# Where the pieces of a top-16 search stand among the row dots of an expert layer

## The chip, the cores and the metric

The kernel runs on one core of a Trainium2 chip. The metric is the device time of one execution in microseconds, as the median of several runs. Lower is better.

## What is computed

One transformer block on 256 tokens of width 2048: a normalised input projection, two attentions (a compressed/selected/windowed one and one with forget gates), a gated merge, an output projection, then an expert layer and a final norm. The change touches the expert layer alone. Cut to what matters:

```python
def peer(x, w_query, sub_keys_1, sub_keys_2, expert_down, expert_up):   # xt: 256 x 2048
    q = (xt @ w_query).reshape(T, 8, 256)
    s1 = einsum('thd,hkd->thk', q[..., :128], sub_keys_1)    # 128 scores a head
    s2 = einsum('thd,hkd->thk', q[..., 128:], sub_keys_2)
    v1, i1 = top_k(s1, 16);  v2, i2 = top_k(s2, 16)
    cand = (v1[..., :, None] + v2[..., None, :])             # 16 x 16 sums
    top_s, pos = top_k(cand, 16)
    eidx = take_along_axis(i1 * 128 + i2, pos)               # 16 experts a head
    g = softmax(top_s)
    a = gelu(einsum('cd,ced->ce', xi, expert_down[eidx]))    # dots with gathered rows
    return einsum('ce,ced->cd', a * g, expert_up[eidx])
```

## The kernel before, in words

Five engines run hand-ordered instruction lists: PE (matmuls), DVE (vector), ACT (scalar), POOL (which issues the gathers) and SP (which issues the plain loads). Nothing reorders them: each list is what the code writes, and an engine that waits holds up all that stands behind it in its list.

**Rows and dots.** Tokens lie on the 128 partitions, in two halves. Slot t of the first half (t = 0 to 127) is the t-th chosen expert of each token; t = 128 to 191 are 64 slots of the second half, packed so that they are filled. For each t, POOL gathers 128 table rows of 2048 floats, 1.0486 MB, into a ring buffer ("row t"), and DVE multiplies and sums it against the token vectors (`dot(t)`, line 2391). From t = 9 to 120 every third row (`PE_SLOTS`) goes to PE instead, which turns it and multiplies it (lines 1109 and 705), ACT copying the turned pieces out; DVE then reads the diagonal seven rows later (`diag_dot`, line 2417). A buffer is gathered into again once its dot is done, and a PE buffer once the turns of the PE row four places earlier are done. PE starts a row's products only after the diagonal of the row two places before it.

**Pairs of heads.** The search is done for pairs k of heads, 0 to 3 for the first half and 4 to 7 for the second. A pair has three pieces on DVE: the lists (`top_lists`, top 16 of two score lists, for each of the two heads), the sums (`top_sums`, top 16 of the sums) and the end (`topk_end`, which finds the expert numbers; for the last pair it also writes the `key_q` tables). ACT then takes the exponentials (`soft_pairs`), and DVE divides by their sum (`topk_weights`). The pieces stand between groups of eight rows, where `TOPK_PARTS` and `between` put them: up to 9 us of them behind one row.

**The query stage** comes just before. PE multiplies four blocks of the query weights, DVE making the low halves of the weights (`lo_piece`, line 2007), and the first eight dots stand between those. The last copy of a query block (`evac(NBLK - 1)`, line 2036) ends the stage on DVE. Behind it come the weights of pair 0 and a few small tables (lines 2642 to 2651).

**Behind the first half.** After dot 127 DVE makes the first half's expert weights (`weights_0`). With them ACT and PE build a table of weights in blocks (lines 1812 to 1830), at a pace that ACT sets. From the eighth block on PE also makes a regrouped copy of the token vectors, which DVE copies out from row 138 on (`x_sets_out`, line 2398). Then the rest of the dots, and the long last stage that streams the 128 MB table `peer_expert_up`.

Of the kernel before, what the change touches and what calls it, by code (L numbers as in the profile page):

```python
# [25 lines left out]
ALU = mybir.AluOpType  # L26
ACT = mybir.ActivationFunctionType
AX_X = mybir.AxisListType.X
# [98 lines left out]
GS = 8  # L127
# [17 lines left out]
WARM = 2  # L145
SCORES_1_AT = 45
NUM0_AT = 57
TOPK_PARTS = {(1, 1): 0, (1, 2): 1}
TOPK_PARTS.update({(2 + j // 3, j % 3): 2 + j * 14 // 18 for j in range(18)})
TOPK_PARTS[7, 2] = 16  # L150
SOFT_LAST_AT = 4
LATE_AT = (42, 50, 58, 66, 74, 82)
LATE_FREE = (0, 0, 0, 0, 16, 32)
# [22 lines left out]
def build(nc, x, norm_mix_gain, w_in, nsa_gate_bias, fox_forget_bias, merge_gate_bias, k_cmp_pos, k_cmp_w1,  # L176
          k_cmp_w2, v_cmp_pos, v_cmp_w1, v_cmp_w2, w_up_nsa, w_up_fox, w_out, norm_ffn_gain, peer_w_query,
          peer_sub_keys_1, peer_sub_keys_2, peer_expert_down, peer_expert_up, norm_final_gain, consts, out):
    with ExitStack() as ctx:
# [31 lines left out]
        def const(name, parts=P):  # L211
            lo, hi = CT[name]
            return ct[0:parts, lo:hi]
# [1271 lines left out]
        def _(act):  # L1485
# [364 lines left out]
            soft_pairs([0])  # L1850
            for r in range(4):
                row_out(r)
            soft_at = {k: TOPK_PARTS[k, 2] for k in range(1, 8)}
            for n_, t in enumerate(PE_SLOTS):
                for k in [k for k in soft_at if GS * soft_at[k] + GS <= t]:
                    soft_pairs([k])
                    del soft_at[k]
                if t == NUM0_AT:
                    lists_out()
                if t == X0_AT:  # L1860
                    for q in range(4):
                        x_groups_out(q)
                for q in range(4):
                    row_out(round_of(n_, q), 4 * n_ + q)
# [80 lines left out]
        def _(dve):  # L1945
# [4 lines left out]
            def seq(ins):  # L1950
                ins.then_inc(dve_seq, 1)
                n[0] += 1

            def settle():

                dve.wait_ge(dve_seq, n[0])
# [47 lines left out]
            def lo_piece(b, p):  # L2004

                dve.wait_ge(hi_done, b * 4 + (p + 1))
                tt(w_lo[:, p % 2], raw[:, p], f32(w_hi[:, p % 2]), ALU.subtract).then_inc(lo_done, 1)  # L2007

            def evac(b):

                dve.wait_ge(piece_used, 4 * (b + 1))
                bank = psum[:, bank_of(b) + 1, :]
                two = bank.rearrange("p (c t) -> p c t", t=SEQ)
                if b < 2:
                    dst = qn[:, 1, 4 * b:4 * b + 4, :].rearrange("p h d -> p (h d)")
                elif b == 2:
                    dst, bank = kvcT[:, 1], two
                elif b < 5:
                    dst = kvsw[:, 1, b - 3].rearrange("p h d -> p (h d)")
                elif b < 9:  # L2020
                    dst, bank = qkfT[:, 4 * (b - 5) + 2:4 * (b - 5) + 4, :], two
                elif b < 11:
                    dst = vf[:, 1, 512 * (b - 9):512 * (b - 9) + 512]
                elif b < QRY0:
                    c = b - OUT0
                    if c == 0:
                        dve.wait_ge(xres_loaded, 16)
                    for half in range(HALVES):
                        o = xres[:, half, 512 * c:512 * c + 512]
                        ins = tt(o, psum[:, bank_of(b) + half, :], o, ALU.add)  # L2030
                    ins.then_inc(dveA, 1)
                    return
                else:
                    c = b - QRY0
                    dst, bank = qT[:, 4 * c + 2:4 * c + 4, :], two
                V.tensor_copy(dst, bank).then_inc(dveA, 1)
# [363 lines left out]
            def dot(t):  # L2400

                d, half, slot = ring_at(t), t // SLOTS, t % SLOTS
                dve.wait_ge(down_in[down_slot[d]], 16 * down_turn[d])
                if t == SLOTS:
                    dve.wait_ge(rT_done, X0_ROUND + 4)
                if t == SLOTS + QSLOTS:
                    dve.wait_ge(x_out, 4)
                row_dot(down_rows[down_slot[d]], xn[:, 0, :] if half == 0 else x_b[slot // QSLOTS][:],
                        dots[:, half, slot:slot + 1]).then_inc(down_used, 1)
# [10 lines left out]
            lo_x(KC, None, 2)  # L2420
            lo_x(KC, None, 3)
            lo_piece(QRY0, 2)
            V.tensor_copy(iota16, const("iota").unsqueeze(2).to_broadcast([P, TOPK, 2 * TOPK]))
            lo_piece(QRY0, 3)

# [33 lines left out]
            lo_piece(NBLK - 1, 3)  # L2459
            dot(6)  # L2460
            dot(7)
            evac(NBLK - 1)
            topk_weights(1, 0, 0, 2)


            def gelu_inner(a, g1, g2):

# [153 lines left out]
                dve.wait_ge(x2_done, 1)  # L2621
                ts(xn[:, 1, OUT_COLS[1]], xres[:, 1, OUT_COLS[1]], rstd[:, i:i + 1], None, ALU.mult).then_inc(y_done, 1)

            def between(G):

                for (k, part), at_ in TOPK_PARTS.items():
                    if at_ + 2 == G and part == 2 and k < 7:
                        topk_weights(k + 1, k // 4, 2 * (k % 4), 2 * (k % 4) + 2)
                for (k, part), at_ in TOPK_PARTS.items():
                    if at_ != G:  # L2630
                        continue
                    half, h = k // 4, 2 * (k % 4)
                    if part == 0:
                        dve.wait_ge(ks_ps, 5 if half == 0 else 6)
                        top_lists(half, h)
                        top_lists(half, h + 1)
                    elif part == 1:
                        top_sums(half, h, h + 2)
                    else:
                        topk_end(half, h, h + 2)  # L2640

            V.tensor_copy(ident_r[:], ident)
            fours = ident.rearrange("p (g t) -> p g t", g=4)
            seq(V.tensor_reduce(quad[:], fours, AX_X, ALU.add))
            seq(tt(sel[:], fours[:, 0], fours[:, 1], ALU.add))
            for g in (2, 3):
                settle()
                seq(tt(sel[:], sel[:], fours[:, g], ALU.add))
            settle()
            V.tensor_copy(sel_r[:], sel[:])  # L2650
            ts(iota_neg[:], iota128[:], -1.0, None, ALU.mult).then_inc(tables_done, 1)
            for G in range(NG):
                for q in range(8 if G == 0 else 0, GS):
                    if G == SPREAD_G and q == 2:
                        dve.wait_ge(numT_done, 1)
                        dve.wait_ge(wT_done, 1)
                    t = GS * G + q
                    if t not in PE_SLOTS:
                        dot(t)
                    if t - DIAG_BEHIND in PE_SLOTS:  # L2660
                        diag_dot(PE_SLOTS.index(t - DIAG_BEHIND))
                    if t in range(X1_DOT, X1_DOT + 16, 2):
                        x_sets_out((t - X1_DOT) // 2)
                    if t == SLOTS + QSLOTS:
                        quad_inner(0)
                    if t == SLOTS + QSLOTS + GS:
                        quad_outer(0)
                between(G)
                if G == SLOTS // GS - 1:
                    weights_0()  # L2670
                if G == NG - 4:
                    topk_weights(8, 1, 6, 8)
# [59 lines left out]
```

## Time and profile before

| | us |
|---|---|
| median of 3 runs | 1940.72 |
| lowest and highest | 1938.71, 1943.75 |
| the profiled execution | 1938.48 |
| its span, first to last instruction | 1936.7 |
| DVE busy in the span | 1480.8 |
| PE busy in the span | 1811.2 |

The profiled execution lies 2.24 us under the median. The query stage ends at about 819 us of the span, the rows of the first half at 1112, those of the second at 1274; the rest is the last stage. A timeline row gives the start of an instruction (or of several merged ones), its duration, engine, line, operation and operands, and in brackets the engine's idle time before it with what ended that. Times of starts are from the span's start.

### The profile page before, as it was taken

What the parts mean: (1) busy time and instruction counts of PE and PEld (TensorE: products, weight loads), DVE (VectorE), ACT (ScalarE), POOL (GpSimd) and SP (SyncE); (2) the same over time, 40 slices, a digit from 0 to 9 for tenths busy, and PEclk for the clock granted to TensorE, in tenths of its full rate; (3) what the DMA queues carried; (4) which work ended last, traced back from release to release, by engine and by line L of the source; (5) the groups of instructions that cost most, each with busy time, mean ns of one, the idle gap of its engine ahead of it and who ended that gap; (6) DMA issues with size and microseconds to landing.
All of it is one profiled execution on the core that took longest, in us unless ns stands there. A gap on an engine that the chain in (4) does not pass through costs nothing.

```text
span 1936.7 us, 26533 instructions
## 1 busy us (share of the span) xinstructions
PE 1811.2 (94%) x10535; PEld 1497.9 (77%) x10535; DVE 1480.8 (76%) x2071; ACT 858.4 (44%) x1262; POOL 557.5 (29%) x369
## 2 busy tenths in 40 slices
PE   8999999999999989989998877679999999999997
PEld 7979987888899879978887744467677776677665
DVE  5454447544456557899999999999899989899888
ACT  4343336444443453332333399854344433444344
POOL 1302300000000001356566668742332114222211
PEclk9999999999999999999999999989999999999999
DMA  7864550365556746899999999999999999999996
GB/s 263 290 232 153 174 174 23 109 196 184 185 193 218 241 152 232 326 410 426 413 425 426 426 413 415 398 365 416 426 427 427 428 428 427 427 427 427 427 426 235
DMA packets 144725, 620.26 MB, mean 320 GB/s; under 512 B 9680, under 2 KB 24288, under 8 KB 86512
## 3 DMA queue, kind: packets, MB, share of 16 engines
q0 software_dynamic: 46352, 336.11, 41.8%
q1 hardware_dynamic: 95760, 280.05, 38.9%
q10 hardware_dynamic: 2512, 2.75, 0.4%
q8 instruction: 64, 1.05, 0.2%
q14 instruction: 37, 0.30, 0.0%
HBM read 616.77 MB, written 2.10 MB: 320 GB/s over the span
## 4 chain that ended last, share of the span: by engine, by line
PE 52%; DMA 18%; DVE 18%; issue 7%; ACT 3%; POOL 2%; DVEq 0%; ACTq 0%; POOLq 0%
PE psum L705 50%; DMA late_rows<-in_peer_expert_down_dram,eidx 10%; DVE down_rows L2391 8%; DMA u_raw<-in_peer_expert_up_dram 6%; DVE late_sum L2549 2%; DMA down_rows<-in_peer_expert_down_dram,eidx 2%; POOL down_rows L1423 2%; DVE u_lo L2528 1%; PE psum L1109 1%; POOL pe_rows L1423 0%; PE psum L723 0%; ACT oh L1822 0%; ACT w_hi L1524 0%; DVE c_b L2558 0%; ACT u_hi L1876 0%
## 5 line engine op out<-in xcount | busy, mean ns | idle before, releaser
L2007 DVE TENSOR_TENSOR w_lo<-raw,w_hi 128x2048 fp32r<-128x2048 f32 x124 | 286.1, 2307 | 329.2 <-ACT w_hi L1524 329.0
L1423 POOL DMA_INDIRECT down_rows<-in_peer_expert_down_dram,eidx x155 | 273.4, 1764 | 619.8 <-DVE eidx L2352 516.8
L1524 ACT CAST w_hi<-raw 128x2048 fp32r<-128x2048 f32 x124 | 236.8, 1910 | 394.4 <-PE psum L705 391.0
L705 PE MATMUL psum<-act_both,w_hi 128*128 128x256 f32 (+1 forms) x1664 | 387.1, 318 | 0.0
L1876 ACT CAST u_hi<-u_raw 128x2048 fp32r<-128x2048 f32 x112 | 214.3, 1914 | 357.7 <-DMA u_raw<-in_peer_expert_up_dram 352.3
L705 PE MATMUL psum<-act_both,w_lo 128*128 128x256 f32 x1088 | 305.0, 280 | 0.0
L705 PEld LDWEIGHTS psum<-act_both,w_hi 128*128 128x128 f32 x1664 | 276.0, 191 | 23.3 <-issue 0.6
L2528 DVE TENSOR_TENSOR u_lo<-u_raw,u_hi 128x2048 fp32r<-128x2048 f32 x112 | 258.2, 2305 | 0.0
L2391 DVE CUSTOM_DVE_ANT_0 down_rows<-down_rows,xn 128x2048 f32<-128x2048 f32 x91 | 205.9, 2288 | 8.7 <-DMA down_rows<-in_peer_expert_down_dram,eidx 8.1
L705 PEld LDWEIGHTS psum<-act_both,w_lo 128*128 128x128 f32 x1088 | 206.9, 190 | 0.0
L705 PE MATMUL psum<-w_hi,act_both 128*128 128x512 f32 x640 | 201.8, 393 | 0.2 <-DVE w_lo L2007 0.2
L705 PE MATMUL psum<-u_hi,c_hi 128*128 128x512 f32 x448 | 185.2, 413 | 10.7 <-DVE c_b L2558 7.8
L705 PE MATMUL psum<-xT,rT 128*128 128x128 f32 x1216 | 164.1, 284 | 21.2 <-DVE dots L2417 13.1
L705 PE MATMUL psum<-u_hi,c_lo 128*128 128x512 f32 x448 | 175.6, 392 | 0.0
L705 PEld LDWEIGHTS psum<-xT,rT 128*128 128x128 f32 x1216 | 150.3, 196 | 30.1 <-ACT rT L1843 17.7
L1843 ACT COPY rT<-psum 128x512 f32<-128x512 f32 x152 | 86.3, 588 | 187.1 <-PE psum L1109 180.5
L1423 POOL DMA_INDIRECT late_rows<-in_peer_expert_up_dram,eidx x64 | 90.3, 1411 | 246.0 <-DVE late_sum L2549 210.0
L2391 DVE CUSTOM_DVE_ANT_0 late_rows<-late_rows,xn 128x2048 f32<-128x2048 f32 x63 | 144.1, 2289 | 17.3 <-DMA late_rows<-in_peer_expert_down_dram,eidx 16.2
L2549 DVE SCALAR_TENSOR_TENSOR late_sum<-late_rows,gw,late_sum 128x2048 f32<-128x2048 f32 x62 | 145.4, 2345 | 2.0 <-DMA late_rows<-in_peer_expert_up_dram,eidx 0.8
L2391 DVE CUSTOM_DVE_ANT_0 down_rows<-down_rows,x_b 128x2048 f32<-128x2048 f32 x64 | 143.3, 2287 | 2.5 <-DMA down_rows<-in_peer_expert_down_dram,eidx 1.7
L1423 POOL DMA_INDIRECT late_rows<-in_peer_expert_down_dram,eidx x63 | 77.8, 1234 | 219.8 <-DVE keep L2391 184.8
L705 PEld LDWEIGHTS psum<-w_hi,act_both 128*128 128x128 f32 x640 | 121.0, 189 | 25.9 <-DVE w_lo L2007 0.6
(352 smaller groups left out, 3032.7 us busy)
## 6 DMA issues: line engine op xcount, KB each, us to landing
u_raw<-in_peer_expert_up_dram SPq DMA_DIRECT2D x128, 1024.0 KB
raw<-in_w_in_dram SPq DMA_DIRECT2D x76, 1024.0 KB, 5.0
raw<-in_w_out_dram SPq DMA_DIRECT2D x16, 1024.0 KB, 4.9
raw<-in_peer_w_query_dram SPq DMA_DIRECT2D x16, 1024.0 KB, 5.1
raw<-in_w_up_nsa_dram SPq DMA_DIRECT2D x8, 1024.0 KB, 5.1
raw<-in_w_up_fox_dram SPq DMA_DIRECT2D x8, 1024.0 KB, 5.0
cmp_w<-in_k_cmp_w_dram SPq DMA_DIRECT2D x4, 1024.0 KB, 10.6
cmp_w<-in_v_cmp_w_dram SPq DMA_DIRECT2D x4, 1024.0 KB, 10.7
```

The costliest lines, as they stand in the source:

```text
L705: return nc.tensor.matmul(*a, skip_group_check=True, **k)
L1109: ins = nc.tensor.transpose(psum[:, r % 2, k * P:(k + 1) * P], src[:, (k0 + k) * P:(k0 + k + 1) * P], ident)
L1423: nc.gpsimd.indirect_dma_start(rows[:], None, table, bass.IndirectOffsetOnAxis(ap=eidx[:, half, slot:slot + 1], axis=0)).then_inc(landed, 16)
L1524: nc.scalar.copy(w_hi[:, p % 2], raw[:, p]).then_inc(hi_done, 1)
L1843: nc.scalar.copy(dst.rearrange("p k t -> p (k t)"), psum[:, r % 2, :]).then_inc(rT_done, 1)
L1876: nc.scalar.copy(u_hi[:, m % 2, :], u_raw[i % 4][:]).then_inc(u_hi_done, 1)
L2007: tt(w_lo[:, p % 2], raw[:, p], f32(w_hi[:, p % 2]), ALU.subtract).then_inc(lo_done, 1)
L2391: return V.tensor_tensor_reduce(out=rows[:], in0=rows[:], in1=x_, scale=1.0, scalar=0.0, op0=ALU.mult, op1=ALU.add, accum_out=out)
L2528: tt(u_lo[i % 4][:], u_raw[i % 4][:], f32(u_hi[:, m % 2, :]), ALU.subtract).then_inc(u_lo_done, 1)
L2549: ins = stt(late_sum[:], late_rows[r][:], w, late_sum[:], ALU.mult, ALU.add)
```

## The change

The table `TOPK_PARTS`, in groups of eight rows, gives way to `TOPK_AT`, in single rows. The two list pieces of a pair become separate entries, and for pairs 2 to 7 the four entries (lists, lists, sums, end) stand some 4.6 rows apart, from row 19 on. In rows (a piece stands behind the row that is named): pair 1 has its sums at 10 and its end at 14; pair 2 stands at 19, 23, 28 and 32; pair 6 has its sums at 101 and its end at 106; pair 7 stands at 111, 115, 120 and 124. Before, with groups as rows: pair 1 at 7 and 15, pair 6 with both its sums and its end at 103, pair 7 with lists at 111, sums at 119 and its end at 135. The weights follow an end by 16 rows. ACT's exponentials of a pair stand before the first PE row behind its end. Dot 8 stands ahead of the last query copy, the weights of pair 0 move behind row 16, and the small tables move into the first query block.

```diff
-TOPK_PARTS = {(1, 1): 0, (1, 2): 1}
-TOPK_PARTS.update({(2 + j // 3, j % 3): 2 + j * 14 // 18 for j in range(18)})
-TOPK_PARTS[7, 2] = 16
+LISTS, SUMS, END = "lists", "sums", "end"
+TOPK_AT = {(1, SUMS): 10, (1, END): 14}
+TOPK_AT.update({u: 19 + 23 * j // 5 for j, u in enumerate(
+    (k, *part) for k in range(2, 8) for part in ((LISTS, 0), (LISTS, 1), (SUMS,), (END,)))})
+FIRST_DOTS = 9
...
-            soft_at = {k: TOPK_PARTS[k, 2] for k in range(1, 8)}
+            soft_at = {k: TOPK_AT[k, END] for k in range(1, 8)}
             for n_, t in enumerate(PE_SLOTS):
-                for k in [k for k in soft_at if GS * soft_at[k] + GS <= t]:
+                for k in [k for k in soft_at if soft_at[k] < t]:
...
             lo_piece(QRY0, 2)
+            V.tensor_copy(ident_r[:], ident)
+            fours = ident.rearrange("p (g t) -> p g t", g=4)
+            seq(V.tensor_reduce(quad[:], fours, AX_X, ALU.add))
+            seq(tt(sel[:], fours[:, 0], fours[:, 1], ALU.add))
+            for g in (2, 3):
+                settle()
+                seq(tt(sel[:], sel[:], fours[:, g], ALU.add))
+            settle()
+            V.tensor_copy(sel_r[:], sel[:])
+            ts(iota_neg[:], iota128[:], -1.0, None, ALU.mult).then_inc(tables_done, 1)
...
             dot(7)
+            dot(8)
             evac(NBLK - 1)
-            topk_weights(1, 0, 0, 2)
...
-            def between(G):
-
-                for (k, part), at_ in TOPK_PARTS.items():
-                    if at_ + 2 == G and part == 2 and k < 7:
-                        topk_weights(k + 1, k // 4, 2 * (k % 4), 2 * (k % 4) + 2)
...
+            def behind_dot(t):
+
+                if t == 2 * GS:
+                    topk_weights(1, 0, 0, 2)
+                for (k, *part), at_ in TOPK_AT.items():
+                    half, h = k // 4, 2 * (k % 4)
+                    if part[0] == END and at_ + 2 * GS == t and k < 7:
+                        topk_weights(k + 1, half, h, h + 2)
+                    if at_ != t:
                         continue
...
+                    if part[0] == LISTS:
+                        dve.wait_ge(ks_ps, k + 2 if half == 0 else 6)
+                        top_lists(half, h + part[1])
+                    elif part[0] == SUMS:
                         top_sums(half, h, h + 2)
                     else:
                         topk_end(half, h, h + 2)
...
             for G in range(NG):
-                for q in range(8 if G == 0 else 0, GS):
+                for q in range(GS):
...
-                between(G)
+                    behind_dot(t)
```

What this does to DVE's list is plainest at two places. The first is DVE at the end of the query stage. `down_rows` are the ring buffers, `qT` takes the last query copy, `small<-gw` begins the weights of pair 0, `ident_r` to `iota_neg` are the small tables and `cand<-val` begins the sums of pair 1. Before:

```order
L2391 ISA down_rows_102,dots<-down_rows_102,xn 128x2048
L2391 ISA dots 128x1
L2036 COPY qT<-psum 128x512
L2368 TENSOR_REDUCE small<-gw_122 128x2
L2370 RECIPROCAL small<-small 128x2
L2372 TENSOR_TENSOR gw_122<-gw_122,small 128x32
L2642 CAST ident_r<-ct 128x128
L2644 TENSOR_REDUCE quad<-ct 128x4
L2645 TENSOR_TENSOR sel<-ct 128x32
L2648 TENSOR_TENSOR sel<-sel,ct 128x32 x2
L2650 CAST sel_r<-sel 128x32
L2651 TENSOR_SCALAR iota_neg<-iota_146 128x128
```

The same place in the changed kernel, from dot 7 to the sums of pair 1:

```order
L2393 ISA down_rows_102,dots<-down_rows_102,xn 128x2048
L2393 ISA dots 128x1
L2393 ISA down_rows_111,dots<-down_rows_111,xn 128x2048
L2393 ISA dots 128x1
L2038 COPY qT<-psum 128x512
L2393 ISA down_rows_103,dots<-down_rows_103,xn 128x2048
L2393 ISA dots 128x1
L2298 TENSOR_TENSOR cand<-val 128x2x64
```

Dot 8 (`down_rows_111`) has moved ahead of the copy, and dot 10 (`down_rows_103`) stands right behind it, where the weights, the tables and the sums stood.

The second place is DVE around dot 127, the last one of the first half (it and dot 126 before it, in `down_rows_102` and `down_rows_109`); `pabf<-dots` begins `weights_0`, and `key_q` ends the end of pair 7. Before:

```order
L2391 ISA down_rows_107,dots<-down_rows_107,xn 128x2048
L2391 ISA dots 128x1
L2391 ISA down_rows_109,dots<-down_rows_109,xn 128x2048
L2391 ISA dots 128x1
L2391 ISA down_rows_102,dots<-down_rows_102,xn 128x2048
L2391 ISA dots 128x1
L2417 ISA diag,dots<-psum,ct 128x128
L2417 ISA dots 128x1
L2468 TENSOR_TENSOR pabf<-dots 128x128
```

Now:

```order
L2352 SCALAR_TENSOR_TENSOR eidf<-key_176 128x32
L2354 CAST eidx<-eidf 128x32
L2361 TENSOR_TENSOR key_q_137<-key_176,quad 128x128 x2
L2361 TENSOR_TENSOR key_q_138<-key_176,quad 128x128 x2
L2393 ISA down_rows_107,dots<-down_rows_107,xn 128x2048
L2393 ISA dots 128x1
L2393 ISA down_rows_109,dots<-down_rows_109,xn 128x2048
L2393 ISA dots 128x1
L2393 ISA down_rows_102,dots<-down_rows_102,xn 128x2048
L2393 ISA dots 128x1
L2419 ISA diag,dots<-psum,ct 128x128
L2419 ISA dots 128x1
```

The end of pair 7, which stood behind dot 135, now stands behind dot 124, three dots ahead of dot 127 and of `weights_0`.

## Rows read from the trace of the kernel before

**Rows 1.** The page's transfer rate, GB/s in 40 slices of 48.4 us

```profile
GB/s 263 290 232 153 174 174 23 109 196 184 185 193 218 241 152 232 326 410 426 413 425 426 426 413 415 398 365 416 426 427 427 428 428 427 427 427 427 427 426 235
```

**Rows 2.** Stretches: length, busy us by engine, PEclk, DMA share, GB/s

```profile
840.00:860.00 20.00, 15.00 (x112) 14.06 (x110) 19.59 (x45) 4.96 (x10) 10.57 (x7) 0.91 0.99 390
940.00:960.00 20.00, 18.84 (x158) 17.64 (x157) 18.80 (x44) 7.14 (x13) 13.67 (x9) 1.00 0.99 393
1160.00:1180.00 20.00, 16.50 (x82) 9.66 (x80) 20.00 (x21) 19.65 (x38) 17.56 (x9) 1.00 0.99 394
```

**Rows 3.** Timeline of DVE, last query copy to dot 8

```profile
819.24 0.69 DVE L2036 COPY qT<-psum 128x512 f32<-128x512 f32 x1 [1.96 <-PE psum L705]
821.40 0.19 DVE L2368 TENSOR_REDUCE small<-gw 128x2 f32<-128x32 f32 x1 [1.47 <-ACT gw L1756]
...
822.05 0.23 DVE L2642 CAST ident_r<-ct 128x128 fp32r<-128x128 f32 x1
...
823.28 0.45 DVE L2296 TENSOR_TENSOR cand<-val 128x128 f32<-128x128 f32 x2
...
826.48 2.29 DVE L2391 CUSTOM_DVE_ANT_0 down_rows<-down_rows,xn 128x2048 f32<-128x2048 f32 x1
```

**Rows 4.** Timeline of DVE: room in the first query block for the tables

```profile
738.09 2.29 DVE L2007 TENSOR_TENSOR w_lo<-raw,w_hi 128x2048 fp32r<-128x2048 f32 x1 [3.17 <-ACT w_hi L1524]
```

**Rows 5.** Timelines of PE and POOL: who waits for late diagonals

```profile
845.29 1.61 PE L705 MATMUL psum<-xT,rT 128*128 128x128 f32 x8 [4.47 <-DVE dots L2417]
...
850.10 2.70 POOL L1423 DMA_INDIRECT pe_rows<-in_peer_expert_down_dram,eidx  x1 [7.83 <-PE psum L1109]
...
942.30 1.49 POOL L1423 DMA_INDIRECT pe_rows<-in_peer_expert_down_dram,eidx  x1 [5.49 <-PE psum L1109]
```

**Rows 6.** Timeline of DVE: starts of pieces and of what follows them

```profile
807.56 0.49 DVE L2268 MAX8 val<-psum 128x8 f32<-128x128 f32 x2
...
810.57 2.29 DVE L2007 TENSOR_TENSOR w_lo<-raw,w_hi 128x2048 fp32r<-128x2048 f32 x1
...
837.55 0.19 DVE L2310 TENSOR_TENSOR gw<-top 128x32 f32<-128x32 f32 x1
...
842.64 2.29 DVE L2391 CUSTOM_DVE_ANT_0 down_rows<-down_rows,xn 128x2048 f32<-128x2048 f32 x1
...
844.85 0.29 DVE L2417 CUSTOM_DVE_ANT_0 diag<-psum,ct 128x128 f32<-128x128 f32 x1
...
845.06 2.29 DVE L2391 CUSTOM_DVE_ANT_0 down_rows<-down_rows,xn 128x2048 f32<-128x2048 f32 x1
...
1131.83 0.19 DVE L2310 TENSOR_TENSOR gw<-top 128x32 f32<-128x32 f32 x1
...
1137.75 2.29 DVE L2391 CUSTOM_DVE_ANT_0 down_rows<-down_rows,x_b 128x2048 f32<-128x2048 f32 x1
```

**Rows 7.** Timeline of DVE: its wait for row 103

```profile
1049.55 2.29 DVE L2391 CUSTOM_DVE_ANT_0 down_rows<-down_rows,xn 128x2048 f32<-128x2048 f32 x1 [1.40 <-DMA down_rows<-in_peer_expert_down_dram,eidx]
```

**Rows 8.** Timeline of DVE: dot 127, its diagonal, dot 128, first `x_b` copy

```profile
1109.73 2.29 DVE L2391 CUSTOM_DVE_ANT_0 down_rows<-down_rows,xn 128x2048 f32<-128x2048 f32 x1
...
1111.95 0.29 DVE L2417 CUSTOM_DVE_ANT_0 diag<-psum,ct 128x128 f32<-128x128 f32 x1
...
1114.14 2.28 DVE L2391 CUSTOM_DVE_ANT_0 down_rows<-down_rows,x_b 128x2048 f32<-128x2048 f32 x1
...
1146.64 0.69 DVE L2398 COPY x_b<-psum 128x512 f32<-128x512 f32 x1 [2.18 <-PE psum L705]
```

**Rows 9.** PE and ACT at the first table blocks; one stretch, columns as rows 2

```profile
1114.36 0.45 PE L1168 MATMUL psum<-ct,gw 128*128 128x128 f32 x1 [3.79 <-DVE gw L2479]
...
1118.71 0.59 ACT L1830 COPY W_a<-psum 128x512 f32<-128x512 f32 x1 [1.06 <-PE psum L705]
1120.48 1.02 ACT L1812 ACTIVATE oh<-psum 128x1024 f32<-128x1024 f32 x1 [1.18 <-PE psum L705]
...
1112.00:1122.00 10.00, 5.82 (x22) 5.21 (x23) 9.42 (x16) 5.82 (x14) 6.46 (x5) 0.50 1.01 426
```

More of the change, by code:

```diff
@@ L2622, in final_1 @@
                 ts(xn[:, 1, OUT_COLS[1]], xres[:, 1, OUT_COLS[1]], rstd[:, i:i + 1], None, ALU.mult).then_inc(y_done, 1)
-            def between(G):
-                for (k, part), at_ in TOPK_PARTS.items():
-                    if at_ + 2 == G and part == 2 and k < 7:
-                        topk_weights(k + 1, k // 4, 2 * (k % 4), 2 * (k % 4) + 2)
-                for (k, part), at_ in TOPK_PARTS.items():
-                    if at_ != G:
-                        continue
[L2632 to L2637, printed above, removed]
+            def behind_dot(t):
[6 more added lines that the diff above has]
+                    if at_ != t:
+                        continue
+                    if part[0] == LISTS:
+                        dve.wait_ge(ks_ps, k + 2 if half == 0 else 6)
+                        top_lists(half, h + part[1])
+                    elif part[0] == SUMS:
                         top_sums(half, h, h + 2)
@@ L2640, in between @@
                         topk_end(half, h, h + 2)
[L2642 to L2651, printed above, removed]
             for G in range(NG):
-                for q in range(8 if G == 0 else 0, GS):
+                for q in range(GS):
                     if G == SPREAD_G and q == 2:
@@ L2657, in _ @@
                     t = GS * G + q
+                    if t < FIRST_DOTS:
+                        continue
                     if t not in PE_SLOTS:
```

## The prediction, made before the changed kernel ran

> **What bounds the kernel now.** I read the page's slices first. From slice 17 (about 823 us) nearly to the end the transfers run at 410 to 428 GB/s [rows 1], so a row of 1.0486 MB takes 2.46 us at 426 GB/s, and from there time can only be gained where the rate falls below that. So I went through the stretch of the dots in windows of 20 us. Two windows of the first half fall short, 840 to 860 at 390 GB/s and 940 to 960 at 393 [rows 2]: 20 x 36/426 = 1.69 us and 20 x 33/426 = 1.55 us of transfer time lost, 3.2 us together. Third, the timeline of DVE. It is hardly ever idle from 820 to 1112, but it does wait for row 103 (1.40 us, until 1049.55 [rows 7]): there the transfers are the bound and DVE has caught up with them. Fourth, what happens behind the first half. Dot 127 and its diagonal (1109.73, 1111.95) release the weights, ACT and PE then build table blocks back to back, and DVE runs ahead to row 138, where it waits 2.18 us for PE's first regrouped copy, until 1146.64 [rows 8]. From there DVE is the bound: 20.00 of 20 us busy from 1160 to 1180, with the transfers down to 394 GB/s for lack of free buffers [rows 2]. So the chain is: rows of the first half, dot 127, weights, eight blocks on ACT (1146.64 - 1111.95 = 34.7 us), the copies, the second half's dots, the last stage, which runs at the transfers' rate. A shift of dot 127 should reach the end whole; a shift of anything between dot 128 and row 138 should not.
>
> **The early part: dot 8, weights, tables.** DVE ends dot 7 at 819.24 - 1.96 = 817.28, waits 1.96 us for PE's last query block and 1.47 us for the exponentials, spends 0.65 us on weights and 1.23 us on tables and 3.20 us on the sums of pair 1 before dot 8 at 826.48 [rows 3]. Now dot 8 fills the first wait, the second is gone (the weights follow row 16), and the tables stand in the first query block, where DVE idles 3.17 us ahead of the next low half [rows 4]: 1.23 us fits, so that costs nothing; were the idle time not there, PE's query block would wait the 1.23 us. The copy moves from 819.24 to 817.28 + 2.21 = 819.49, 0.25 us that only PE's wait for the first gathered PE row sees. Then four dots at 2.21, the sums at 3.20 and the end at 5.09 (842.64 - 837.55) [rows 6] put dot 16 at 820.1 + 8.84 + 8.29 = 837.2 instead of 842.64, 5.4 us earlier with 0.65 of it still owed.
>
> **The first gap goes.** PE sits 4.47 us until the diagonal behind dot 16 is read, and POOL 7.83 us behind it before it may refill that PE buffer at 850.10 [rows 5]; this is the gap of 840 to 860. With the diagonal 5.4 us earlier POOL's wait is 2.4 us and the queue does not run dry: 1.69 us regained.
>
> **The second gap goes.** At 942.30 POOL has waited 5.49 us for PE [rows 5], which still drags the early delay and was held again by the 9 us of pieces that stood behind row 47. PE is now at least the 4.47 us earlier, and no piece is longer than 5.1 us: 1.55 us regained. At worst it stays. So rows arrive 3.2 us earlier from 960 on (bounds: 0, if POOL is held elsewhere, and about 4.2, if every stretch ran at its best rate).
>
> **The steady part.** A pair costs DVE two lists at 3.0 (810.57 - 807.56), 3.20, 5.09 and 0.65, or 14.9 us [rows 3, 6]; 18.4 rows between pairs cost 12.3 dots at 2.21 and 6.1 diagonals at 0.21, or 28.4. That is 43.3 us against 18.4 x 2.46 = 45.3 us of transfers. DVE gains 2 us a pair, so it is at the transfers' heels. Stepping row by row from dot 8 with these prices I find no slack left to the arriving row at 64, 82, 97, 106 and 115. Here smaller pieces bring nothing by themselves: DVE cannot pass the rows.
>
> **The last pair, the term that decides.** Its end, 5.92 us with the tables that it writes (1137.75 - 1131.83 [rows 6]), stood behind dot 135, where DVE had 2.18 us to spare even so [rows 8]. It was free there. Now it stands behind dot 124, in front of dot 127. From dot 115 on DVE carries 10 dots (22.1), 4 diagonals (0.85), one list (3.0), the sums (3.2), weights (0.65) and this end (5.92) to dot 127: 35.7 us, for 12 rows that take 29.5. Row 115 arrives at 1049.55 + 29.5 - 3.2 = 1075.9, so dot 127 starts at 1111.6 instead of 1109.73, 1.9 us later. (The same count for the kernel before, from dot 103 with 18 dots, 8 diagonals, two weights, two sums, two lists and one end, gives 1049.55 + 39.8 + 1.7 + 18.8 = 1109.85 against 1109.73 seen.) Without regained gaps it is +5.1, with 4.2 regained +0.9.
>
> **Behind it.** DVE reaches row 138 after 2.2 + 11 x 2.21 = 26.5 us and waits 34.7 - 26.5 = 8.2 us there, the 2.18 and the 5.92 of before in one: the moved work becomes a wait. Transfers idle more, but behind row 139 DVE is the bound with the same work, so the 1.9 us stay. ACT's exponentials of the last pair stand in the fourth block, now long ready: no change. The other exponentials move by a PE row or less, ahead of a diagonal that PE waits for anyway: nothing.
>
> **Sum.** The profiled execution took 1938.48 us, 2.24 under the median: 1938.48 + 1.9 = 1940.4, or 1940.72 + 1.9 = 1942.6 as a median.
>
> **The rivals.** (a) The end is hidden after all, and only the gaps count: 1940.72 - 3.2 = 1937.5. It needs DVE to wait for rows between 124 and 127; before, it did not wait there even without the end, so I hold it unlikely. (b) Slower: no gap closes, because PE or POOL is held by something else (PE is 18.8 of 20 us busy [rows 2]), and the end is paid in full: +5.1, 1945.8. The point is DVE's wait at row 115: if rows arrive there no earlier than before, this decides. (c) PE idles longer before the weights: it finishes the last PE row earlier and the weights come later. Already a wait of 3.79 us leaves it at a granted clock of 0.50, 1.2 GHz, from 1112 to 1122, and ACT waits 1.06 and 1.18 us for slow blocks [rows 9]. If two more blocks run at that level it costs another 2.2 us: 1944.8. The Trainium skill, TensorE: Matmul & The Clock Gate, section What's actually happening, has the half clock as the default that only activity lifts; the trace agrees at 1112 (0.50 behind a wait), and by that rule alone a longer wait ahead of the blocks would rather lengthen than shorten the slow stretch, which would make (c) the forecast. No row shows a longer wait here, so I keep it as a rival. (d) It does not do what it says: dot 127 does not move, because DVE's early gain and the end cancel: 1940.7.
>
> **How the numbers follow.** Forecast (+0.9 to +3.5) 0.45; (c) 0.14; (b) and beyond 0.17; (a) 0.14; (d) 0.10. The range reaches down to (a), 1937.0, and up past (b) to 1947.0. A difference of 0.3%, 5.8 us, is about what a measurement can tell from none. Faster by that (under 1934.9) needs more than all the lost transfer time: 0.04. Slower by that (over 1946.5) needs (b) together with (c): 0.13. The rest, 0.83, is no difference.
>
> **What would show it.** Right: the last query copy without a wait ahead of it; POOL's longest wait for PE near 850 under 4 us and both poor windows at 420 GB/s or more; DVE without slack but waiting for rows now and then up to row 115; dot 127 starting 1 to 3 us later than 1109.73; a wait of about 8 us before the first `x_b` copy, which starts near 1148.5; everything behind shifted alike. Wrong: dot 127 before 1109, or the copy's start and the end of the span moving by different amounts, or a wait for lists, exponentials or tables that was not there.

## The result, and the profile after

The changed kernel takes 1944.02 us (median of 18 runs, 1940.25 to 1949.17) against 1940.61 for the kernel before measured beside it (18 runs, 1937.69 to 1944.16): a ratio of 1.002, 95% interval 1.0013 to 1.0028, or 2.5 to 5.4 us more. That is inside the 0.3% that the prediction called no difference, and 1.4 us above the 1942.6 that it named. The profiled execution (1944.83 us) has a span of 1942.7 us, 6.0 more than that of before; it lies 0.8 us above its median, where that of before lies 2.1 us under its own.

The page's transfer rates after, in 40 slices, as [rows 1]:

```profile
GB/s 262 292 230 152 174 174 23 111 193 195 186 182 224 237 147 250 328 426 425 426 426 426 420 358 410 402 361 416 426 427 427 428 427 428 427 427 428 427 408 239
```

Windows after (length, busy us of PE, PEld, DVE, ACT, POOL, then PEclk, DMA share, GB/s), as [rows 2]:

```profile
840.00:860.00 20.00, 18.84 (x158) 17.64 (x157) 19.50 (x49) 6.74 (x12) 16.39 (x11) 1.00 1.01 425
940.00:960.00 20.00, 18.88 (x156) 17.75 (x156) 17.62 (x49) 6.93 (x14) 15.96 (x11) 1.00 1.01 426
1116.00:1126.00 10.00, 6.99 (x25) 5.99 (x25) 9.59 (x12) 6.24 (x15) 6.76 (x4) 0.52 0.99 389
1146.00:1150.00 4.00, 4.00 (x20) 2.72 (x20) 0.00 (x0) 3.94 (x9) 0.00 (x0) 0.57 1.01 428
1160.00:1180.00 20.00, 16.64 (x81) 9.41 (x74) 20.00 (x21) 19.60 (x39) 17.56 (x9) 0.92 0.99 378
```

Both poor windows are gone: 390 became 425 and 393 became 426 GB/s. In return slice 23 (1117 to 1166) falls from 413 to 358. The rows of the first half come earlier, and yet the kernel is not faster. The timeline of DVE after, as [rows 3, 6, 8], says where the gain went:

```profile
817.34 2.29 DVE L2393 CUSTOM_DVE_ANT_0 down_rows<-down_rows,xn 128x2048 f32<-128x2048 f32 x1
819.55 0.69 DVE L2038 COPY qT<-psum 128x512 f32<-128x512 f32 x1
...
837.30 2.29 DVE L2393 CUSTOM_DVE_ANT_0 down_rows<-down_rows,xn 128x2048 f32<-128x2048 f32 x1
...
1054.19 2.29 DVE L2393 CUSTOM_DVE_ANT_0 down_rows<-down_rows,xn 128x2048 f32<-128x2048 f32 x1 [1.44 <-DMA down_rows<-in_peer_expert_down_dram,eidx]
...
1076.13 2.29 DVE L2393 CUSTOM_DVE_ANT_0 down_rows<-down_rows,xn 128x2048 f32<-128x2048 f32 x1
...
1081.61 2.29 DVE L2393 CUSTOM_DVE_ANT_0 down_rows<-down_rows,xn 128x2048 f32<-128x2048 f32 x1 [0.19 <-issue]
1084.45 2.29 DVE L2393 CUSTOM_DVE_ANT_0 down_rows<-down_rows,xn 128x2048 f32<-128x2048 f32 x1 [0.55 <-DMA down_rows<-in_peer_expert_down_dram,eidx]
...
1102.22 0.19 DVE L2312 TENSOR_TENSOR gw<-top 128x32 f32<-128x32 f32 x1
...
1108.14 2.29 DVE L2393 CUSTOM_DVE_ANT_0 down_rows<-down_rows,xn 128x2048 f32<-128x2048 f32 x1
...
1112.56 2.29 DVE L2393 CUSTOM_DVE_ANT_0 down_rows<-down_rows,xn 128x2048 f32<-128x2048 f32 x1
1114.78 0.29 DVE L2419 CUSTOM_DVE_ANT_0 diag<-psum,ct 128x128 f32<-128x128 f32 x1
...
1150.56 0.69 DVE L2400 COPY x_b<-psum 128x512 f32<-128x512 f32 x1 [9.18 <-PE psum L707]
```

The rows, in order: dot 8; the last query copy, now without a wait; dot 16; dot 106 with its wait; dot 115; dot 116 behind the last list; dot 118 with its wait; the start of pair 7's end; dot 125, with which that piece is over; dot 127; the last diagonal; the first `x_b` copy. The end of pair 7 takes 1108.14 - 1102.22 = 5.92 us in front of dot 127, which starts 2.83 us later than before. The copy starts 3.92 us later, behind a wait of 9.18 us where 2.18 stood.

Three rows of PE and ACT after, as [rows 9]: PE idles 13.40 us before the weights instead of 3.79, and ACT waits for the first slow blocks as before.

```profile
1117.20 0.45 PE L1170 MATMUL psum<-ct,gw 128*128 128x128 f32 x1 [13.40 <-DVE gw L2490]
...
1121.54 0.59 ACT L1832 COPY W_a<-psum 128x512 f32<-128x512 f32 x1 [1.05 <-PE psum L707]
1123.31 1.02 ACT L1814 ACTIVATE oh<-psum 128x1024 f32<-128x1024 f32 x1 [1.18 <-PE psum L707]
```

### The profile page after: what moved, and what is told of

It reads as the page before. It is cut to its first block, busy times and chain, and to the rows that moved or that the text cites. A ratio compares the mean times of both kernels' runs of the same rounds, so it can differ in the third digit from the quotient of the medians.

```text
span 1942.7 us, 26549 instructions
## 1 busy us (share of the span) xinstructions
PE 1811.9 (93%) x10535; PEld 1501.6 (77%) x10535; DVE 1481.3 (76%) x2071; ACT 857.9 (44%) x1262; POOL 575.0 (30%) x369
## 3 DMA queue, kind: packets, MB, share of 16 engines
q8 instruction: 64, 1.05, 0.2%
## 4 chain that ended last, share of the span: by engine, by line
PE 59%; DVE 15%; DMA 15%; issue 6%; ACT 4%; POOL 1%; DVEq 0%; ACTq 0%; POOLq 0%
PE psum L707 56%; DVE down_rows L2393 7%; DMA u_raw<-in_peer_expert_up_dram 6%; DMA late_rows<-in_peer_expert_down_dram,eidx 6%; DMA down_rows<-in_peer_expert_down_dram,eidx 3%; PE psum L1111 1%; DVE late_sum L2560 1%; DVE u_lo L2539 1%; POOL down_rows L1425 1%; DVE w_lo L2009 1%; ACT w_hi L1526 1%; PE psum L725 0%; ACT oh L1824 0%; ACT u_hi L1878 0%; ACT rT L1845 0%
## 5 line engine op out<-in xcount | busy, mean ns | idle before, releaser
L1425 POOL DMA_INDIRECT down_rows<-in_peer_expert_down_dram,eidx x155 | 269.3, 1738 | 631.7 <-DVE eidx L2354 516.8
L1425 POOL DMA_INDIRECT late_rows<-in_peer_expert_up_dram,eidx x64 | 99.1, 1548 | 239.1 <-DVE late_sum L2560 201.5
L1425 POOL DMA_INDIRECT late_rows<-in_peer_expert_down_dram,eidx x63 | 84.9, 1348 | 215.4 <-DVE keep L2393 177.6
```

The costliest lines, as they stand in the source:

```text
L1425: nc.gpsimd.indirect_dma_start(rows[:], None, table, bass.IndirectOffsetOnAxis(ap=eidx[:, half, slot:slot + 1], axis=0)).then_inc(landed, 16)
```

## The experiments

The stages ahead of the first gather vary by some us from one profiled execution to the next: the gather of row 0 is issued between 754.87 and 760.60 us in the eleven profiles. So the table counts places from that issue (the start in the trace less the start of that gather), and gives the median of each kernel with its ratio to the kernel before measured beside it.

| kernel | row 0 issued | dot 127 | first `x_b` copy | its wait | end of span | median us | ratio, 95% |
|---|---|---|---|---|---|---|---|
| before | 756.40 | 353.3 | 390.2 | 2.18 | 1180.3 | 1940.61 | |
| changed | 756.34 | 356.2 | 394.2 | 9.18 | 1186.3 | 1944.02 | 1.0020 (1.0013 to 1.0028) |
| e_end_late | 754.87 | 350.8 | 387.7 | 2.18 | 1179.1 | 1937.87 | 0.9987 (0.9976 to 0.9997) |
| b_end_early | 760.60 | 355.3 | 397.9 | 8.09 | 1188.4 | 1948.19 | 1.0036 (1.0022 to 1.0050) |
| a_early_back | 755.39 | 357.5 | 394.4 | 8.08 | 1186.6 | 1943.92 | 1.0024 (1.0013 to 1.0035) |
| b_early | 757.22 | 352.5 | 389.2 | 2.00 | 1179.8 | 1938.08 | 0.9988 (0.9979 to 0.9997) |
| e_end_late_x7 | 754.95 | 350.1 | 384.7 | 0 | 1175.2 | 1933.11 | 0.9960 (0.9947 to 0.9973) |
| e_x6 | 755.50 | 356.0 | 384.8 | 0 | 1176.1 | 1934.76 | 0.9967 (0.9955 to 0.9979) |
| a_warm | 755.36 | 356.8 | 400.6 | 9.67 | 1190.4 | 1947.98 | 1.0042 (1.0026 to 1.0057) |
| a_warm56 | 758.99 | 357.1 | 392.1 | 6.14 | 1183.1 | 1943.74 | 1.0016 (1.0007 to 1.0025) |
| e_late_warm29 | 755.62 | 350.8 | 385.7 | 0.23 | 1179.2 | 1937.04 | 0.9979 (0.9969 to 0.9989) |

The theory: two lost stretches of transfers close, worth 3.2 us, and pair 7's end costs more than that because it moved from a place where DVE waited anyway into the way to dot 127. The main rival: its place does not matter.

**Pair 7's end back (e_end_late).**

```
 FIRST_DOTS = 9
+TOPK_AT[7, END] = 135
```

> The changed kernel with one thing undone: the end of pair 7 (5.92 us on DVE) stands behind row 135 again instead of behind row 124, everything else as changed. My theory: the moved end delays dot 127, and through it the weights, the table blocks, the first x_b copy and the whole second half. Then dot 127 starts 5.9 us earlier than in the changed kernel (1106.6 instead of 1112.56), the first x_b copy follows at about 1144 with DVE waiting about 2 us for it instead of 9.18, and the total is about 6 us lower: 1938, 2.5 below the kernel before, the 3.2 us of the two closed gaps. Rival 1, the place of the end is irrelevant (DVE waits for rows between 124 and 127 or for the copy anyway, and the small pieces or the tables cost the time): dot 127 moves by under 1.5 us and the total stays at 1944. Rival 2, the end does delay dot 127, but the last stage is bound by transfers that do not start earlier: the copy moves 6 us, the total by under 2.

The timeline of DVE: dot 127, the last diagonal and the first copy.

```profile
1105.66 2.29 DVE L2394 CUSTOM_DVE_ANT_0 down_rows<-down_rows,xn 128x2048 f32<-128x2048 f32 x1
1107.88 0.28 DVE L2420 CUSTOM_DVE_ANT_0 diag<-psum,ct 128x128 f32<-128x128 f32 x1
...
1142.57 0.69 DVE L2401 COPY x_b<-psum 128x512 f32<-128x512 f32 x1 [2.18 <-PE psum L708]
```

Counted from row 0, dot 127 comes 5.4 us earlier than in the changed kernel and the copy 6.5; the median falls by 6.15. The wait is 2.18 us again, to the hundredth that of before [rows 8]. The end's place decides, and both rivals fall. What is left, 2.4 us under the kernel before, is what the rest of the change brings: 2.5 at dot 127 and at the copy.

**The end alone, in the kernel before (b_end_early).**

```
-TOPK_PARTS[7, 2] = 16
+TOPK_PARTS[7, 2] = 15
```

> The kernel before with one thing added: the end of pair 7 stands between dot 127 and the weights of the first half instead of behind row 135. My theory: dot 127 stays at 1109.7, the weights come 5.9 us later, the wait ahead of the first x_b copy grows from 2.18 to about 8.1, the copy moves from 1146.6 to about 1152.5 and the total rises by 5.9 to about 1946.5 (1947.6 if the longer idle time of PE costs it more slow blocks, as in the changed kernel). Rival, the DVE wait at row 138 has room for it: the copy starts within 1 us of 1146.6, the total stays at 1940.6.

The timeline of DVE: dot 127, the start of the end of pair 7, the first copy.

```profile
1115.89 2.29 DVE L2391 CUSTOM_DVE_ANT_0 down_rows<-down_rows,xn 128x2048 f32<-128x2048 f32 x1
1118.31 0.18 DVE L2310 TENSOR_TENSOR gw<-top 128x32 f32<-128x32 f32 x1
...
1158.53 0.69 DVE L2398 COPY x_b<-psum 128x512 f32<-128x512 f32 x1 [8.09 <-PE psum L705]
```

The same piece now starts at 1118.31 between dot 127 and the weights. The copy comes 7.7 us later than before, counted from row 0. Of these, 2.0 lie ahead of dot 127, which the edit doesn't touch (this execution lost more transfer time between 820 and 980), so that 5.7 remain for the end, near the 5.92 expected. The median rises by 7.9 (4.3 to 9.7 by the interval, which holds 5.9). The wait of 8.09 us is the 2.18 and the end in one. The rival falls.

**The early part undone (a_early_back).** Dot 8, tables and the weights of pair 0 (the text below calls them those of pair 1) go back to their old places; the small pieces stay.

```
-FIRST_DOTS = 9
+FIRST_DOTS = 8
...
-            dot(8)
             evac(NBLK - 1)
+            topk_weights(1, 0, 0, 2)
...
-                if t == 2 * GS:
-                    topk_weights(1, 0, 0, 2)
```

> The changed kernel with its early part undone: dot 8 behind the last query copy, tables behind that copy, weights of pair 1 ahead of dot 8. The pieces of pairs 2 to 7 stay as changed. My theory for the first gap: dot 16 comes at 842.6 instead of 837.3, POOL waits about 7.8 us for PE near 850 again and the window 840 to 860 falls back to about 390 GB/s, 1.7 us of transfers lost; the window 940 to 960 stays near 426 or loses at most half of its gain. Row 115 and dot 127 come 1.7 us later (1114.3), the total is 1945.7. Rival, the gaps were closed by the smaller pieces alone: 840 to 860 stays above 420 GB/s, dot 127 within 0.5 of 1112.6, the total 1944.0. Second rival, both gaps open again: dot 127 at 1115.8, the total 1947.2.

Its two windows, and then POOL's waits near 830 and its longest waits behind that, from its timeline:

```profile
840.00:860.00 20.00, 14.92 (x109) 14.12 (x110) 19.66 (x50) 5.18 (x9) 6.38 (x7) 0.91 1.01 426
940.00:960.00 20.00, 18.84 (x157) 17.64 (x156) 18.79 (x50) 7.07 (x15) 15.52 (x10) 1.00 0.91 363
```

```profile
829.81 0.94 POOL L1425 DMA_INDIRECT pe_rows<-in_peer_expert_down_dram,eidx  x1 [2.24 <-PE psum L1111]
...
849.12 0.94 POOL L1425 DMA_INDIRECT pe_rows<-in_peer_expert_down_dram,eidx  x1 [9.07 <-PE psum L1111]
...
922.61 0.94 POOL L1425 DMA_INDIRECT pe_rows<-in_peer_expert_down_dram,eidx  x1 [8.13 <-PE psum L1111]
...
939.79 2.79 POOL L1425 DMA_INDIRECT pe_rows<-in_peer_expert_down_dram,eidx  x1 [4.75 <-DVE dots L2393]
```

It did the opposite of what I expected: the first gap stays closed although POOL waits 9.07 us at 849.12, longer than the 7.83 of before [rows 5], and the second opens, at 363 GB/s. So one long wait of POOL is not enough to lower the rate near 850; before, another stood ahead of it, in the timeline of POOL of the kernel before:

```profile
829.05 2.75 POOL L1423 DMA_INDIRECT pe_rows<-in_peer_expert_down_dram,eidx  x1 [4.67 <-DVE dots L2391]
```

That wait, for a dot held up by weights, tables and sums, is gone with the sums behind dot 10. It is the pair of waits that fits both traces; neither wait was put back by itself. (How many transfers were still queued at either wait, no view here shows.) The median is that of the changed kernel, 1943.92: dot 127 is 1.3 us later, the copy 0.2.

**The early part alone, in the kernel before (b_early).**

```
             dot(7)
+            dot(8)
             evac(NBLK - 1)
-            topk_weights(1, 0, 0, 2)
...
+                    if t == 2 * GS:
+                        topk_weights(1, 0, 0, 2)
```

and the tables moved into the first query block, as in the change.

> The kernel before with the early part of the change alone: dot 8 ahead of the last query copy, the tables in the first query block, the weights of pair 1 behind row 16. Lists, sums and ends keep their old places, pair 7's end behind row 135. What the runs so far showed: with the early part undone the first gap stayed closed and the second opened again. Theory: the second gap hangs on the early part (POOL waits for PE, which carries the early delay that far), and the first on the sums of pair 1 or on the early part, either of which frees buffers in time. Then both windows, 840 to 860 and 940 to 960, are above 415 GB/s here, dot 127 comes 2.5 us earlier counted from the issue of row 0, and the total is 1937.5 to 1938, the same as the changed kernel with pair 7's end put back: the smaller pieces bring nothing. Rival, the second gap needs the smaller pieces as well: 940 to 960 at about 393 GB/s, dot 127 1 us earlier, the total 1939 to 1940.

The same two windows, and POOL's longest waits:

```profile
840.00:860.00 20.00, 18.59 (x156) 17.42 (x155) 19.44 (x60) 6.84 (x13) 13.84 (x10) 1.00 1.01 426
940.00:960.00 20.00, 18.33 (x153) 17.14 (x152) 17.74 (x40) 6.99 (x13) 15.19 (x9) 1.00 0.96 372
```

```profile
870.30 1.77 POOL L1423 DMA_INDIRECT pe_rows<-in_peer_expert_down_dram,eidx  x1 [9.44 <-PE psum L1109]
...
923.23 1.76 POOL L1423 DMA_INDIRECT pe_rows<-in_peer_expert_down_dram,eidx  x1 [8.00 <-PE psum L1109]
...
940.42 2.54 POOL L1423 DMA_INDIRECT pe_rows<-in_peer_expert_down_dram,eidx  x1 [6.09 <-PE psum L1109]
```

The first gap closes, although POOL waits 9.44 us at 870.30; the second stays: here the rival of this run is right. Either part alone closes the first gap; the second needs both, and the diagonal of row 51, one of PE's, shows why. It starts 188.7 us behind the issue of row 0 before (at 945.12), 186.3 with the small pieces alone (941.69), 184.9 with the early part alone (942.11) and 182.0 with both (938.38): two delays of about 2.4 and 3.8 us that about add up (6.7 with both). The first and the last of these rows:

```profile
945.12 0.29 DVE L2417 CUSTOM_DVE_ANT_0 diag<-psum,ct 128x128 f32<-128x128 f32 x1
```

```profile
938.38 0.29 DVE L2419 CUSTOM_DVE_ANT_0 diag<-psum,ct 128x128 f32<-128x128 f32 x1 [0.50 <-PEq L1126]
```

With either delay left, POOL waits 8 us near 923 and then 4.75 or 6.09 us near 940, and 363 to 372 GB/s follow; before it was 7.41 at 925.12 and then the 5.49 of [rows 5]. In the changed kernel the two waits are shorter, and the rate stays at 426. From POOL's timeline of it:

```profile
919.51 0.94 POOL L1425 DMA_INDIRECT pe_rows<-in_peer_expert_down_dram,eidx  x1 [5.55 <-PE psum L1111]
...
936.69 1.99 POOL L1425 DMA_INDIRECT pe_rows<-in_peer_expert_down_dram,eidx  x1 [4.30 <-PE psum L1111]
```

So the second gap, too, has a pair of waits in each trace that shows it. The median is 1.8 us under the kernel before, dot 127 is 0.8 earlier, as the rival had it (1 us); the total of 1938.08 lies nearer to the theory's and decides nothing.

**The copies begun sooner (e_end_late_x7, e_x6).** If the wait ahead of the first copy is the wait that the end was turned into, PE's regrouped copies can be put ahead by whole table blocks to take it away.

The first is e_end_late with one block, the second the changed kernel with two:

```
-X1_BLOCK, X1_DOT = 8, 138
+X1_BLOCK, X1_DOT = 7, 138
```

```
-X1_BLOCK, X1_DOT = 8, 138
+X1_BLOCK, X1_DOT = 6, 138
```

> The changed kernel with pair 7's end behind row 135 again, and PE's regrouped copies begun one table block earlier (seven blocks behind the weights instead of eight; a block takes 3.79 us). Theory: the wait of 2.18 us ahead of the first x_b copy goes, DVE is the bound from there on, and all of it reaches the end: 1937.9 - 2.2 = 1935.7; ACT's wait for the first quad weights falls from about 3.3 to about 1.1 us. Rival, the blocks on ACT or the transfers of the last stage are next at once: 1937.9, and the time shows up in front of the last stage.

> The changed kernel, pair 7's end left where the change put it, with PE's regrouped copies begun two table blocks earlier (six behind the weights). Theory: the wait of 9.18 us ahead of the first x_b copy shrinks by 7.6 to about 1.6, the second half's dots start 7.6 us earlier and the total is 1944 - 7.6 = 1936.4: the end of pair 7 is then paid out of the wait that it made. Rival, ACT's blocks and not DVE's dots set the start of the last stage (ACT waits only 3.5 us for the quad weights and 4.9 us at its last wait): the gain is 4.9 at most, 1939.

The first copy, of e_end_late_x7 and then of e_x6, from DVE's timelines:

```profile
1139.70 0.69 DVE L2401 COPY x_b<-psum 128x512 f32<-128x512 f32 x1
```

```profile
1138.06 2.29 DVE L2393 CUSTOM_DVE_ANT_0 down_rows<-down_rows,x_b 128x2048 f32<-128x2048 f32 x1
1140.33 0.69 DVE L2400 COPY x_b<-psum 128x512 f32<-128x512 f32 x1
```

Neither row has a wait. In e_end_late_x7 the copy comes 3.0 us earlier than in e_end_late, 2.2 from the wait and 0.7 from dot 127, and the end of the span 3.8. The median is 1933.11, 6.8 under the kernel before measured beside it and 2.6 under the 1935.7 expected; the wait of 2.2 us that went does not account for that much. In e_x6 the end of pair 7 stays where the change put it, dot 127 stays late (356.0), and the copy comes 9.4 us earlier than in the changed kernel: the wait is gone whole, not down to 1.6 us. The median is 1934.76, 5.1 under the kernel before, somewhat better than I expected, and the ACT rival (1939) falls. Both beat both kernels, by 0.3 to 0.6%; their intervals overlap, so the runs do not rank them.

**PE kept busy before the weights (a_warm, a_warm56, e_late_warm29).** These ask what the half clock behind the weights costs. Matmuls of no use are added; nothing is left out. The three differ in their number, 100, 56 and 29, the last on top of e_end_late.

```
             pe.wait_ge(topk_read, 5)
+            for _ in range(100):
+                mm(psum[:, 5, 0:P], ident, ident, start=True, stop=True)
             weights_T()
```

> The changed kernel with 100 matmuls of no use (128x128, about 0.115 us each at full clock, 11.5 us) on PE between the distances of block 1 and the wait for the weights, where it is idle for 13.40 us. Nothing is left out. My theory: the granted clock then stays at 1.00 up to the weights at 1117.2, ACT's waits of 1.05 and 1.18 us for slow blocks shrink to under 0.3 each, and the first x_b copy starts 2 to 3 us earlier (1147.6 to 1148.6 instead of 1150.56); the total is 1941 to 1942. Rival 1, ACT alone sets the pace of the blocks and the clock costs nothing: copy within 0.5 of 1150.6, total 1944. Rival 2, the low clock near 1147 comes from the blocks themselves, and only the first blocks gain: copy 1 us earlier, total 1943.

The timeline of PE, where one such matmul shows as two instructions:

```profile
1103.27 22.49 PE L707 MATMUL psum<-ct 128*128 128x128 f32 x200
1125.60 0.27 PE L1170 MATMUL psum<-ct,gw 128*128 128x128 f32 x1
```

and, of DVE, the first copy:

```profile
1155.97 0.69 DVE L2402 COPY x_b<-psum 128x512 f32<-128x512 f32 x1 [9.67 <-PE psum L707]
```

I had taken 0.115 us for one, from rows that count instructions. One takes 0.225, so the row of them ended at 1125.6, over 8 us after the weights were there, and the total rose. As a test of the total it failed. But from the weights' transpose to the first copy it took 1155.97 - 1125.60 = 30.4 us, against 32.3 before (1146.64 - 1114.36, [rows 8, 9]) and 33.4 in the changed kernel. So it was repeated with fewer:

> As the run with 100 matmuls of no use, but 56: each took 0.218 us there, so that they ended at 1125.6, 8.4 us after the weights were there. 56 take 12.2 us of the 13.40 us for which PE is idle. With the clock at 1.00 the way from the weights to the first x_b copy took 30.4 us there, against 33.4 in the changed kernel and 32.3 in the other runs. Theory: weights at 1117.2, no slow block, copy at 1147.6, the total 1942.5 (1.5 below the changed kernel, of which 1.1 is a second slow stretch that only its own profile had). Rival: the last stage does not pass it on, 1944.

> The changed kernel with pair 7's end behind row 135 again, and 29 matmuls of no use (6.5 us by the 0.225 us that each took in the run with 56) in the 7.44 us for which PE waits for the weights there. Nothing is left out. Theory: the wait ahead of the weights halves PE's clock for the first table blocks, and this costs 1.9 us between the weights and the first x_b copy (32.3 us in five runs with an idle PE, 30.4 in the two with a busy one); DVE still waits 2.18 us for that copy, so the wait falls to about 0.3 and the total from 1937.9 to about 1936. Rival: a wait of 7.44 us costs less clock than one of 13.4, and the copy comes under 0.5 us earlier: 1937.9.

The weights of a_warm56 on PE, ACT's first block behind them and the first copy, its granted clock at that time, and the weights and first copy of e_late_warm29:

```profile
1120.63 0.33 PE L1170 MATMUL psum<-ct,gw 128*128 128x128 f32 x1 [0.83 <-DVE gw L2492]
...
1123.95 0.58 ACT L1834 COPY W_a<-psum 128x512 f32<-128x512 f32 x1
1124.90 1.02 ACT L1816 ACTIVATE oh<-psum 128x1024 f32<-128x1024 f32 x1 [0.37 <-PE psum L707]
...
1151.06 0.69 DVE L2402 COPY x_b<-psum 128x512 f32<-128x512 f32 x1 [6.14 <-PE psum L707]
```

```profile
1120.00:1130.00 10.00, 5.80 (x34) 4.63 (x35) 9.97 (x11) 8.30 (x19) 6.77 (x4) 1.00 0.99 381
```

```profile
1110.92 0.33 PE L1171 MATMUL psum<-ct,gw 128*128 128x128 f32 x1 [0.89 <-DVE gw L2493]
...
1141.34 0.69 DVE L2403 COPY x_b<-psum 128x512 f32<-128x512 f32 x1 [0.23 <-PE psum L708]
```

Both take 30.4 us from the weights to the copy, at a granted clock of 1.00, and ACT's waits of 1.05 and 1.18 us shrink to none and 0.37. In e_late_warm29 the wait at the copy falls from 2.18 to 0.23, as expected, and the copy comes 2.0 us earlier than in e_end_late, counted from row 0. In the totals less than that is seen: 1937.04 and 1937.87, and 1943.74 beside 1944.02, differences that these runs do not resolve; the rival of a_warm56, that the last stage does not pass the gain on, is not excluded.

## Why the prediction was right, and where it was off

**The early part** came as worked out: the copy without a wait at 819.55 (819.49 predicted), dot 16 at 837.30 (837.2), POOL's wait for PE near 850 down to 1.98 us at 837.66 and 0.87 at 857.76 (2.4), no wait for tables, lists or weights in their new places.

**The gaps** both closed. Counted by the bytes of the gathers, those of the rows up to 115 had been moved 320.7 us after the issue of row 0 before and 317.5 now: the 3.2 us of the sum. DVE saw less of it. By the prediction's rates row 106 was to arrive at 1049.55 + 3 x 2.46 - 3.2 = 1053.7 and row 118 at 1083.3; DVE waited for them until 1054.19 and 1084.45. For the second gap both reasons that I gave (PE's delay, shorter pieces) were needed. For the first my remedy was enough, but the reason was incomplete: that POOL's wait of 7.83 us is the gap does not hold, since a_early_back closes the gap without the early part, with POOL waiting longer than before.

**The steady part.** DVE caught up with the rows: of the places that I named (64, 82, 97, 106 and 115) it waited at the first four, 0.85 to 1.44 us, and also at rows 65, 88 and 118. Dot 115 started at 1076.13 where 1075.9 was worked out, but this closeness is partly luck: DVE had no wait there, row 115 was in, and its own work behind row 106 set the start. That the small pieces bring nothing by themselves was wrong in one place: without them the second gap stays.

**The last pair**, the term that decides, had the right mechanism and too small a size: dot 127 at 1112.56 for 1111.6, +2.83 us for +1.9. The step took the 35.7 us of work from dot 115 to dot 127 as gapless. DVE had in fact to wait once more, 0.55 us for row 118, and the 0.19 us that the list left idle ahead of dot 116 is the rest of the 36.43 measured; 0.2 us more is dot 115's later start. Taking the pair's end out again moved everything behind it by 5.4 to 6.5 us, and adding it to the kernel before by 5.7.

**Behind it**, the wait of 8.2 us was 9.18, and the copy came at 1150.56 for 1148.5. Of the 2.1 us, 1.0 is dot 127's and 1.1 is a second stretch at half clock, 0.57 from 1146 to 1150, in which PE's copies run. Rival (c) had named this price, but not as a consequence of the longer wait: a_early_back, with PE idle for 11.56 us, has no such stretch and takes 32.3 us from weights to copy as the kernel before does; e_x6, with 13.32 us, has a clock of 1.00 from 1146 to 1150. Why the profile of the changed kernel has it, the runs do not tell.

**Shifted alike.** Up to the last dot of the second half yes: the copy +3.92 us, dot 191 +3.9 (1275.56 and 1271.68). The span's end is +6.0, so the last stage adds 2.1 in this pair of profiles. The prediction had named such unequal shifts of copy and end as a sign of being wrong, and by that sign "everything behind it shifted alike" failed here. Over the nine experiments the end moves by 0.2 us less to 3.5 us more than the copy, with no order that follows an edit, and the medians of the two kernels differ by only 3.4. So the end of a single profiled execution can differ by some us that are not the edit's. What the last stage adds in one execution or another stays open.

**The rivals.** (a) gave 1937.5: this is about what e_end_late reaches (1937.87), with the end put back; with the end in front of dot 127 it is not hidden. (b) needed the gaps to stay open: they closed. (c) gave 1944.8, nearer to the 1944.02 measured than my 1942.6. The longer wait did lengthen the slow stretch (a granted clock of 0.51 from 1105 to 1116 and 0.52 from 1116 to 1126, against 0.50 from 1112 to 1122 before), but from 1105 to 1116 PE had nothing to do. So the first slow blocks cost no more than before (ACT's waits of 1.05 and 1.18 us), and only the 1.1 us near 1146 are of the kind that (c) named. (d) needed dot 127 to stand still: it moved by 2.8.

## What to carry to other kernels

Before moving a piece of work, ask what stands behind it until the next wait that ends last: where an engine waits anyway, the piece is free; ahead of an operation that releases a chain on other engines, it is paid in full, even when it only looks rearranged on its own engine. A wait that grows by just the length of the moved piece shows that the chain and not the engine sets the pace; then move the consumer's input ahead (here the regrouped copies, by whole blocks) or put the piece back. Closing a gap in the transfers can need two causes removed at once, so undo each part alone before crediting either.

## What was unexpected of the hardware

The price of the half clock behind PE's wait does not grow with the wait here. With PE idle for 3.79, 7.44, 10.26 and 11.56 us ahead of the weights (before, e_end_late, b_end_early, a_early_back) it took 32.3 us from them to the first copy each time, and 30.4 with PE kept busy up to 0.83 or 0.89 us before them. The weights on PE in e_end_late, then the weights and the first copy in a_early_back:

```profile
1110.29 0.45 PE L1171 MATMUL psum<-ct,gw 128*128 128x128 f32 x1 [7.44 <-DVE gw L2491]
```

```profile
1117.56 0.45 PE L1170 MATMUL psum<-ct,gw 128*128 128x128 f32 x1 [11.56 <-DVE gw L2480]
...
1149.83 0.69 DVE L2400 COPY x_b<-psum 128x512 f32<-128x512 f32 x1 [8.08 <-PE psum L707]
```

So 1.9 us were lost already in the kernel before. The changed kernel, with 13.40 us, took 33.4: its first slow blocks cost the same, and the other 1.1 us belong to the second slow stretch near 1146, whose cause is open.

A wait of POOL of 9.07 us before refilling a PE buffer did not lower the transfer rate (426 GB/s) where one of 7.83 us had been followed by 390: there another wait, of 4.67 us, stood some 20 us ahead. Both gaps show such a pair in every trace that has them, but a pair can also pass: in e_end_late POOL waited 7.59 and 4.64 us at 886.41 and 894.48, and the rate from 880 to 900 stayed at 424 to 429 GB/s. How much waiting it takes is not shown.
